# Input projection with standing tokens and strips for the samples, dealt places, and column halves for the last down weights

**Profile.** How to read it: one execution, slowest core, us unless ns; L and a number is a source line. 1 busy time by engine, 2 the same in 40 slices (tenths; PEclk the granted TensorE clock), 3 DMA queues, 4 the chain that set the end, 5 groups by cost and what they waited for, 6 DMA issues and landing times.

```text
span 1042.1 us, 10934 instructions
## 1 busy us (share of the span) xinstructions
PE 943.4 (91%) x4761; PEld 555.5 (53%) x4761; DVE 265.5 (25%) x378; ACT 141.9 (14%) x325; POOL 46.5 (4%) x85
## 2 busy tenths in 40 slices
PE   4999999999989999999977899997889778997984
PEld 3777777777766666777754334432343223432331
DVE  2004989882143330101133101100011100111001
ACT  4111112121124441000010010001000010100100
POOL 3000010101110000000000000000000000000000
PEclk9999999999999999999987999999999899998998
DMA  9964599964958997419438999999999999999991
GB/s 310 375 223 167 193 404 401 361 233 155 316 210 340 351 360 286 150 42 411 192 143 338 381 373 422 421 422 421 422 422 421 421 421 421 421 422 421 421 401 48
DMA packets 80020, 340.29 MB, mean 327 GB/s; under 512 B 7202, under 2 KB 11148, under 8 KB 54446
## 3 DMA queue, kind: packets, MB, share of 16 engines
q1 hardware_dynamic: 60239, 296.45, 71.6%
q10 hardware_dynamic: 15808, 33.84, 8.8%
q0 software_dynamic: 3920, 9.25, 2.5%
HBM read 329.71 MB, written 12.24 MB: 328 GB/s over the span
## 4 chain that ended last, share of the span: by engine, by line
PE 75%; DMA 21%; DVE 1%; ACT 1%; issue 1%; POOL 0%; SPq 0%; ACTq 0%; POOLq 0%; DVEq 0%
PE PS L860 71%; DMA ring<-in_w_up 8%; DMA ring<-in_w_gate 4%; DMA aux<-in_w_down 2%; DMA aux<-in_w_up 2%; DMA ring<-in_w_down 2%; DMA small<-in_small 1%; PE PS L889 1%; PE PS L875 1%; PE PS L925 1%; DMA x_scr<-Z 1%; DMA X<-x_scr,pidx 1%; PE PS L1123 1%; DVE Z L1711 0%; DVE HT L1711 0%
## 5 line engine op out<-in xcount | busy, mean ns | idle before, releaser
L860 PE MATMUL PS<-HT,ring 128*128 128x288 f32 x1536 | 382.9, 408 | 0.7 <-issue 0.6
L860 PEld LDWEIGHTS PS<-HT,ring 128*128 128x128 f32 x1536 | 288.1, 190 | 86.7 <-issue 9.5
L860 PE MATMUL PS<-ring,Z 128*64 128x512 f32 (+2 forms) x912 | 242.0, 591 | 25.7 <-DMA ring<-in_w_up 7.2
L860 PEld LDWEIGHTS PS<-ring,Z 128*64 128x64 f32 (+1 forms) x912 | 83.9, 142 | 150.4 <-issue 144.4
L860 PE MATMUL PS<-ring,HT 128*64 128x512 f32 x416 | 116.7, 616 | 10.3 <-DMA ring<-in_w_up 6.2
L860 PE MATMUL PS<-aux,Z 128*64 128x512 f32 (+2 forms) x208 | 72.5, 524 | 3.5 <-ACT aux L795 1.4
L860 PEld LDWEIGHTS PS<-ring,HT 128*64 128x64 f32 x416 | 37.2, 142 | 69.4 <-issue 69.2
L860 PE MATMUL PS<-Z,X 128*128 128x256 f32 x128 | 41.5, 458 | 11.0 <-DMA X<-x_scr,pidx 5.3
L860 PEld LDWEIGHTS PS<-Z,X 128*128 128x128 f32 x128 | 32.8, 325 | 27.5 <-issue 13.0
L686 ACT ACTIVATE aux<-PS 128x288 f32<-128x288 f32 x32 | 13.1, 410 | 227.1 <-PE PS L860 227.1
L1771 DVE TENSOR_TENSOR Z<-Z,PS 128x512 f32<-128x512 f32 x8 | 5.5, 688 | 146.7 <-PE PS L860 146.7
(11 more groups left out here) (211 smaller groups left out, 574.0 us busy)
## 6 DMA issues: line engine op xcount, KB each, us to landing
ring<-in_w_gate SPq DMA_DIRECT2D x27, 2048.0 KB, 21.6
ring<-in_w_up SPq DMA_DIRECT2D x25, 2048.0 KB, 20.9
ring<-in_w_down SPq DMA_DIRECT2D x23, 2048.0 KB, 22.5
ring<-in_w_in ACTq DMA_DIRECT2D x12, 2048.0 KB, 17.2
ring<-in_w_o SPq DMA_DIRECT2D x8, 2048.0 KB, 13.0
ring<-in_cache_v SPq DMA_DIRECT2D x8, 1536.0 KB, 7.6
ring<-in_cache_v SPq DMA_DIRECT2D x32, 384.0 KB, 8.5
aux<-in_w_gate SPq DMA_DIRECT2D x5, 2048.0 KB, 25.3
```

What stands on the lines that cost most here:

```text
L860: return pe.matmul(out, lhsT, rhs, start=start, stop=stop, skip_group_check=True)
```

**Timings so far.**

| what | value |
|---|---|
| median of 3 runs | 1043.04 us (1042.38 to 1043.97) |
| the profiled execution | 1043.99 us, its span 1042.1 us |
| PE busy | 943.4 us (91%) |
| DVE, ACT, POOL busy | 265.5, 141.9, 46.5 us |
| chain that ended last | PE 75%, DMA 21% |
| w_in, one load of 2 MB, issue to landing | 17.2 us (median) |
| DMA queue q0 (software) | 3920 packets, 9.25 MB, 2.5% of the 16 engines' span |
| HBM read, written | 329.71 MB, 12.24 MB |

**Task.**

```python
z = _rms_norm(x, ln1_w) @ w_in                 # (288, 2048) @ (2048, 4096) -> q | k | v | u
attn = merge of three dilated window attentions(q, k, v, cache_k, cache_v)
pool, _ = _pool_mix(u, prefix, start, w_pool, pool_scale)
x = x + concat(attn, pool) @ w_o
# _hier_moe, h = _rms_norm(x, ln2_w)
g_top = argmax(h @ w_rg + b_rg)                # one of 4 groups for each token
top_v, top_i = lax.top_k(le_g, 2)              # two of the group's 4 experts
a, b = einsum('nd,edf->nef', h, w_gate), einsum('nd,edf->nef', h, w_up)
y = einsum('nef,efd->nd', silu(a) * b * gates, w_down)
```

**Change tried.** There are three parts. In the projection the tokens stand in TensorE and the 512 weight columns of a tile move: two chunks of 128 tokens with 16 products each, and for the 32 sample tokens 16 products dealt over four strips of 32 output columns, whose four partial sums ScalarE copies to SBUF and one product with a folding matrix adds. The results come out with tokens on the partitions, so there are no transposes back. In the routing, an empty place of a group gets the row index 288, past the bound, so that it is neither gathered nor scattered, and place 16 e' + e goes to partition 8 e + e' instead of 16 e' + e. For the last pair of experts the down weights come in column halves, and the combining of columns 0 to 1023 stands ahead of the product that needs the last weights.

```diff
     for k, (t0, n) in enumerate(CHUNKS):
-        r[:, 5 * P + k] = t0 + np.arange(P)
+        r[:, 5 * P + k] = TOK - t0 - np.arange(P)
         r[:n, 5 * P + 3 + k] = 1.0
...
     v_new = KT[:, :]
-    zTs = zT[:, :].rearrange("p (b t) -> p b t", b=2)
-    dT = [zTs, ring[:, 3, 3 * AW:3 * AW + 2 * TOK].rearrange("p (c t) -> p c t", t=TOK)]
+    part, fold = zT[:, 0:TILE], aux[:, 3776:3776 + NS]
+    dT = [zT[:, :].rearrange("p (b t) -> p b t", b=2), ring[:, 3, 3 * AW:3 * AW + 2 * TOK].rearrange("p (c t) -> p c t", t=TOK)]
     v_tile = [ring[:, 2 * n:2 * n + 2, :].rearrange("p a n -> p (a n)")[:, 0:7 * AW].rearrange(
...
         sp.dma_start(T, bass.AP(g_scr.tensor, 0, [[1, P], [384, H], [1, 256]])).then_inc(T_in, 16)
-        sp.wait_ge(proj_done, 28)
+        sp.wait_ge(proj_done, 21)
         values(0)
-        sp.wait_ge(proj_done, 32)
+        sp.wait_ge(proj_done, 24)
         values(1)
...
                 half = q % 2
-                if not pieces:
+                if last and k == 3 and q >= 4:
+                    dst = slots[n].rearrange("p (f n) -> p f n", n=D // 2)
+                    r = pieces - 1
+                    sp.dma_start(dst[:, 2 * r:2 * r + 2, :], src[:, 2 * r:2 * r + 2, half * D // 2:(half + 1) * D // 2]
+                                 ).then_inc(landed[n] if r else piece_in[q - 3], 16)
+                elif not pieces:
                     sp.dma_start(dst, src[:, half * 2:half * 2 + 2, :]).then_inc(landed[n], 16)
...
-        def block_out(i, q, done, turn0):
-
-            act.wait_ge(done, 8 * i + (q + 1))
-            act.wait_ge(zT_turned, 8 * i + (8 * turn0 + q + 1))
-            act.activation(zTs[:, q % 2, :], PS[:, q % 2, 0:TOK], ACT.Copy).then_inc(zT_moved, 1)
+        def chunk_out(n, k, bank, done, count):
+
+            m = CHUNKS[k][1]
+            act.wait_ge(done, count)
+            act.activation(z[0:m, k, n * TILE:(n + 1) * TILE], PS[0:m, bank, :], ACT.Identity,
+                           scale=stat[0:m, 8 + k:9 + k]).then_inc(z_moved, 1)
...
         for g in range(32):
-            i, q = g // 8, g % 8
-            block_out(i, q, proj_done, 0)
+            nb, r = g // 4, g % 4
+            if r == 1:
+                if nb == 7:
+                    for n in range(2):
+                        act.wait_ge(near_out[n], 16 * 4 * DEC_B // 2)
+                chunk_out(nb, 0, 0, proj_done, 3 * nb + 1)
+                act.wait_ge(proj_done, 3 * nb + 2)
+                act.activation(part, PS[:, 2, :], ACT.Copy).then_inc(part_moved, 1)
+            if r == 2:
+                if nb == 0:
+                    act.wait_ge(xT_stored, 16 * 4)
+                chunk_out(nb, 2, 3, fold_done, nb + 1)
+            if r == 3:
+                chunk_out(nb, 1, 1, proj_done, 3 * nb + 3)
             if g == 0:
...
                                   xT[:, 4 * n:4 * n + 4, :]).then_inc(xT_stored, 16)
-            if g == 4:
-                act.wait_ge(xT_stored, 16 * 4)
-            if g == 31:
-                for n in range(2):
-                    act.wait_ge(near_out[n], 16 * 4 * DEC_B // 2)
-            if q in (4, 7):
-                par = q // 7
-                act.wait_ge(zT_turned, 8 * i + (4 * par + 6))
-                for k, (t0, m) in enumerate(CHUNKS):
-                    act.activation(z[0:m, k, (2 * i + par) * TILE:(2 * i + par + 1) * TILE],
-                                   PS[0:m, 2 + k, :], ACT.Identity, scale=stat[0:m, 8 + k:9 + k]).then_inc(z_moved, 1)
             if g == 8:
...
                 near_scores((g - 12) // 2)
-            if q in (3, 7) and i < 3:
-                load_columns(act, w_in_t, (2 * i + 2 + q // 7) * TILE, q // 7)
+            if r == 3 and nb < 6:
+                load_columns(act, w_in_t, (nb + 2) * TILE, nb % 2)
             if g == 21:
...
-        def column_block(i, q):
-
-            def turn_block(q):
-                pe.wait_ge(zT_moved, 8 * i + (q + 3))
-                if q % 4 == 0:
-                    pe.wait_ge(z_moved, 6 * i + (3 * (q // 4) + 3))
-                for k, (t0, m) in enumerate(CHUNKS):
-                    ins = pe.transpose(PS[0:m, 2 + k, (q % 4) * P:(q % 4 + 1) * P], zTs[:, q % 2, t0:t0 + m], eye)
-                ins.then_inc(zT_turned, 1)
-
-
-            pe.wait_ge(zT_moved, 8 * i + (q + 1))
-            for half in range(2):
-                s = 2 * (q // 4) + half
-                if q % 4 == 0:
-                    pe.wait_ge(landed[s], 16 * i + 16)
-                w = ring[:, s, :].rearrange("p (c n) -> p c n", n=TILE)
+        def column_part(n, r):
+
+            halves = [ring[:, 2 * (n % 2) + h, :].rearrange("p (c n) -> p c n", n=TILE) for h in range(2)]
+
+            def tokens(k, bank, half):
+
+                t0, m = CHUNKS[k]
                 for c in range(8):
                     cc = half * 8 + c
-                    ins = mm(PS[:, q % 2, 0:TOK], w[:, c, (q % 4) * P:(q % 4 + 1) * P], hT[:, cc, :],
-                             cc == 0, cc == DC - 1)
-            ins.then_inc(proj_done, 1)
-            if q:
-                turn_block(q - 1)
-            if q == 7:
-                turn_block(7)
+                    ins = mm(PS[0:m, bank, :], hT[:, cc, t0:t0 + m], halves[half][:, c, :], cc == 0, cc == DC - 1)
+                return ins
+
+            if r == 0:
+                if n:
+                    pe.wait_ge(z_moved, 3 * n + 1)
+                pe.wait_ge(landed[2 * (n % 2)], 16 * (n // 2) + 16)
+                tokens(0, 0, 0)
+            elif r == 1:
+                pe.wait_ge(landed[2 * (n % 2) + 1], 16 * (n // 2) + 16)
+                tokens(0, 0, 1).then_inc(proj_done, 1)
+                if n:
+                    pe.wait_ge(part_moved, n)
+                else:
+                    pe.wait_ge(xT_kept, 12)
+                for cc in range(DC):
+                    j = 32 * (cc % 4)
+                    ins = mm(PS[j:j + NS, 2, :], hT[:, cc, SEQ:TOK], halves[cc // 8][:, cc % 8, :],
+                             cc < 4, cc >= DC - 4)
+                ins.then_inc(proj_done, 1)
+            elif r == 2:
+                if n:
+                    pe.wait_ge(z_moved, 3 * n + 3)
+                else:
+                    pe.wait_ge(fold_ready, 1)
+                tokens(1, 1, 0)
+                pe.wait_ge(part_moved, n + 1)
+                mm(PS[0:NS, 3, :], fold, part, True, True).then_inc(fold_done, 1)
+            else:
+                tokens(1, 1, 1).then_inc(proj_done, 1)
...
                 pe.wait_ge(ppt_moved, i)
-            else:
-                pe.wait_ge(zT_moved, 2 + 32)
             for par in range(2):
...
                 at = [slot_of(it, k, 8 + 2 * half + e) for e in range(2)]
-                split = last and k == 3
-                if split:
-                    pe.wait_ge(piece_in[1 + half], 32)
-                else:
-                    for n, count in at:
-                        pe.wait_ge(landed[n], count)
+                for n, count in at:
+                    pe.wait_ge(landed[n], count)
                 w = [slots[n].rearrange("p (f n) -> p f n", n=D) for n, _ in at]
                 for g in range(8):
-                    f, q = (g % 2, g // 2) if half and not split else (g // 4, g % 4)
-                    if split and g == 4:
-                        for n, count in at:
-                            pe.wait_ge(landed[n], count)
+                    f, q = (g % 2, g // 2) if half else (g // 4, g % 4)
                     ff = half * 2 + f
...
                 ins.then_inc((d0_used, down_done)[half], 1)
+
+            def down_columns(half, piece):
+
+                k = 3
+                if half == 0 and piece == 0:
+                    pe.wait_ge(hidT_moved, it * 4 + (k + 1))
+                    pe.wait_ge(out_moved, it * 16 + 4 * k)
+                at = [slot_of(it, k, 8 + 2 * half + e) for e in range(2)]
+                if piece == 0:
+                    pe.wait_ge(piece_in[1 + half], 32)
+                else:
+                    for n, count in at:
+                        pe.wait_ge(landed[n], count)
+                w = [slots[n].rearrange("p (f n) -> p f n", n=D // 2) for n, _ in at]
+                for qq in range(2):
+                    q = 2 * half + qq
+                    for f in range(2 * piece, 2 * piece + 2):
+                        for e in range(2):
+                            ins = mm(PS[64 * e:64 * e + 64, 3 + q, :], HIDT[:, f, 64 * e:64 * e + 64],
+                                     w[e][:, f, qq * TILE:(qq + 1) * TILE], f == 0, f == 3)
+                            if half and q == 2 and f == 0 and e == 0:
+                                ins.then_inc(d0_used, 1)
+                    if piece:
+                        ins.then_inc(down_part if q < 3 else down_done, 1)
...
                     turn_hidden(k)
-                    down(k, 0)
-                    down(k, 1)
-                    for q in range(4):
-                        combine_late(q)
+                    down_columns(0, 0)
```

(36 more changed lines are left out.)

**Predicted.** The prediction took TensorE in the input projection, the weight stream from about 625 us on and a serial tail as bounds. Projection 9, routing 7 and tail 4 made 20 us off, so 1023 us, range 1013 to 1033.

**Effect.** The kernel needs nearly the same time, 0.3% less.

| | before | with the change |
|---|---|---|
| median of 13 runs | 1043.04 us (1040.91 to 1044.51) | 1040.14 us (1034.72 to 1045.41) |
| ratio | | 0.997, 95% interval 0.9957 to 0.9983 |
| span of the profiled execution | 1042.1 us | 1038.8 us |

What follows compares the result with a forecast made beforehand.

Steps and rivals of the forecast that it cites:

- The other two parts, worth 11 us by the forecast: Routing and tail: the forecast took 7 us off for the routing and 4 us off for the tail.
- A block of 128 columns costs 8.29 us in the old form: Projection: a plain block takes 8.29 us start to start, 7.96 of it passes, so a tile of four 33.2 us.
- the 8 us that the loop over the tiles was to save: Projection: a tile turned round costs 1.0 us less, 8 us over eight tiles.
- A tile of the new form costs 32.2 us: Projection: 27.5 us for token products, 3.8 for the samples' strips and 0.86 for the fold make 32.2 us a tile.
- The strips of 32 output columns overlap: Projection: the samples' 16 products on four column strips should take 3.8 us a tile.
- 42 was forecast for that case: Projection, strips not overlapping: a tile takes 42 us, the kernel ends near 1103 us; slower had chance 0.04.
- The end of the stage is 1 us shorter: End of projection: the last tile ends on one copy instead of transposes and three copies, 1 us more saved.
- The 9 us pass on, since VectorE's work ends in time: Projection: VectorE's key work should still end ahead of its reader, so the 9 us saved pass on.
- Five transfers in the saturated stream lose 56 rows each, as empty places of the routing are no longer moved, 5.5 us: Routing: three scatters and two gathers each lose on average 56 rows of 8 KB, together 2.3 MB, 5.5 us.
- The first gather is 1.5 us shorter: Routing: the first gather, which TensorE waits for, was put at 1.5 us shorter.
- The tail loses 4 us: Tail: two combines ahead of the landing save 1.5 us, no scatter ahead of the last 1.6, fewer rows 1.

**Why the prediction was wrong.**

The forecast was 1023 us, 20 less than before. The measured time is 1040.14 us against 1043.04. The direction was right, but most of the sum was not there.

**Main cause.** The new form of the projection costs nearly what the old one did: 32.41 us for a tile of 512 columns against 32.69. It saved 2.2 us over eight tiles and 2.2 us at the end of the stage, and then lost 4.6 us in the profiled execution, where TensorE waited 3.0 us for a load of near keys (the latest keys of a sample's cache, which TensorE turns between the parts of the projection) and worked at half clock behind it. With seven of the eight near-key loads left out the changed kernel took 1036.05 us (ratio 0.9911, interval 0.9893 to 0.9930), while the same edit left the kernel before where it was (0.9999). With the projection as the only change it was 1041.04 us (0.9973, interval 0.9959 to 0.9988), so it carries nearly all of what there is. The other two parts, worth 11 us by the forecast, gave ratios of 0.9998 (the places of the routing) and 0.9989 (the column halves of the last down weights) alone, neither clear of 1.

Step by step:

- *A block of 128 columns costs 8.29 us in the old form.* This failed first, and it was the costliest misreading. The block it was read from, at 248.94 us, lies behind the turning of the new keys and does not follow its own kind. Of the blocks that follow each other, each takes 7.76 + 0.33 = 8.09 us. Times four and times eight, the 0.20 us are 6.4 of the 8 us that the loop over the tiles was to save. The wait for the last block's copy, 0.65 us in every two tiles, was left out and hid part of it: a tile cost 32.69 us, not 33.2 and not 32.36, and the term was 4 us too large over eight tiles.
- *A tile of the new form costs 32.2 us.* Nearly right: 32.41, 2 us more over eight tiles. The passes of 512 columns follow each other every 0.43 us: 27.5 us for 64 of them, 3.4 for the strips, 0.9 for the fold, 31.8 in all. The other 0.6 us, by the distances of ScalarE's copies (3.61, 8.07 and 7.00 us where the passes alone make 3.43, 7.72 and 6.86), lie in the four changes a tile between wide products and the narrow ones of the samples. The samples, 32 tokens of 288, cost 3.61 us on the strips and about 1 more with the fold that adds the four partial sums; as columns of the old form they were a ninth of 4 x 7.76 us, 3.4 us. What the transposes had cost (1.3 us a tile) went there.
- *The strips of 32 output columns overlap.* Right: the samples' 16 products took 3.61 us on four strips and 13.85 us with all on one, which made a tile 82.03 - 39.34 = 42.7 us (42 was forecast for that case) and the kernel 1121.32 us. By the Trainium skill, page "TensorE: Matmul & The Clock Gate", section "Measured speedup vs the span model", three column tiles of 32 outputs and 512 columns ran 2.38 times as fast as one after the other. The trace agrees that such tiles overlap, and with four of them in fp32 it shows 3.84.
- *The end of the stage is 1 us shorter.* Under-sized: 3.0 us from the last product to the next stage became 0.8.
- *The 9 us pass on, since VectorE's work ends in time.* No wait for VectorE's work appeared, but another reader was overlooked: TensorE itself, which turns the near keys between the parts. At the place where it waited, the old form needed the load 17.6 us after its issue and the load took 16.0. The new form has a short and a long pair of parts and needed it after 15.2 us, and the load took 18.3, 2.8 us behind the landing of a 2 MB w_in load issued ahead of it on the same queue. Either shift alone would have cost under 1 us (an estimate: 16.0 - 15.2 and 18.3 - 17.6). A change in the grain of the main work moved both the deadline and the landing of a side task that the change does not mention.
- *Clock behind the wait*, a term the forecast did not have. The granted clock was 1.00 up to the wait of 3.0 us and 0.50 (1.2 GHz) in the 3 us behind it. By the Trainium skill, page "TensorE: Matmul & The Clock Gate", section "Part 1: The HAM clock gate (the "warmup" mystery)", the gate follows how busy TensorE has been lately; the trace agrees. With the projection as the only change, 2.8 us of waiting left the clock at 1.00, so this loss does not come in every execution.
- *Five transfers in the saturated stream lose 56 rows each, as empty places of the routing are no longer moved, 5.5 us.* Wrong in full: none of the five lost a row. The old index of an empty place was already past the bound in every scatter, and the gathers of the third and fourth groups read their rows from the scatter's list. The third group's gather moved 0.86 MB before and after. Only the first two gathers had moved full sets (1.05 MB each, afterwards 0.70 and 0.33), and they come ahead of the stream. The bound of the indirect DMAs, 287, against a spare row's index of 288 and more, would have told this.
- *The first gather is 1.5 us shorter.* 0.5 us: 6.12 to 5.61 (with only the projection changed 6.35, with only the places 5.89). Its time is mostly not its bytes, since a third of them went.
- *The tail loses 4 us.* About 1 us, and not clear of the noise. Two of the four combining products did move ahead of the last weights, and the first half scatter is issued at 1023.33 us instead of 1029.72. But the chain now starts at the landing of the last but one pair of pieces, with 11.08 us of TensorE behind it and no further wait, where 6.44 us followed the last landing. From the last landing to the last scatter's issue 9.0 us became 7.6. From the last whole w_up load to the last scatter the old tail took 38.7 us in two profiled executions and 40.3 in two others, the new one 37.8, 38.1, 38.6 and 39.4. The pieces of 4 KB rows took 1.75 to 2.44 us to issue instead of 0.43, and the engines moved 369 GB/s instead of 421 between 990 and 1000 us. That this cost time is not shown: with the down weights as the only change the issues were as slow (1.40 to 2.51 us), and the rate stayed at 409 GB/s or more from 980 to 1010 us.
- *The value stage*, 1.5 us shorter in the profiled execution, is not put down to the change. Its first stretch takes 4.7 us there, with a granted clock of 1.00 between 305 and 320 us; 6.2 us before, 6.3 with the new projection alone and also 6.3 with only the places changed, all three at 0.89; and 8.0 with the near-key loads left out, at 0.77.

What stays open is how the 3 us divide to better than 1 us, since single executions of one kernel differ by more than that, and why the near-key load took 2 us longer in the new form.

**What to carry to other kernels.**

Take the cost of a repeated unit from many repetitions, here 65.37 us for eight blocks, and never from one pair of rows beside other work: an error of 2.5% in the block was 6.4 of the 8 us claimed for the loop. Before a saving in bytes is counted, read from the queue's own rows what each transfer moved before, since a bound may already leave out what seems to be moved. When the grain of the main loop changes, list every task that is interleaved with it on a fixed count and compare the shortest new gap, not the mean, with the longest time of its load in the trace: 15.2 us against 16.0 would have shown a wait here, though not its size.

**What was not expected of the hardware.**

- Strips of 32 output columns with different weights and different moving data overlap 3.84 times out of 4, in fp32 with two passes each (3.61 us against 13.85).
- A wait of 3.0 us cost 4.6: the clock was granted at 0.50 from 159 to 162 us, behind it. A wait of 2.8 us at the same place, with only the projection changed, left the clock at 1.00.
- A load of 512 KB took 18.3 us where the six others of the same execution took 3.5 to 7.6; it landed 2.8 us behind a 2 MB load that had been issued 18 us ahead of it on the same queue. In two other profiled executions it landed 2.5 and 2.7 us behind it.
- A gather that leaves out its empty rows moves fewer bytes in the same number of packets: 144 packets with 1.05 MB before and with 0.33 MB after.
- In the whole change with the near keys loaded once, the projection's first passes of 512 columns were 0.85 us apart for some 4 us, as at half clock, though the granted clock of that stretch reads 1.00. In the timeline of TensorE's weight loads:

```profile
25.27 0.34 PEld L863 LDWEIGHTS PS<-ring,HT 128*128 128x128 f32 x1 [0.52 <-issue]
26.12 0.34 PEld L863 LDWEIGHTS PS<-ring,HT 128*128 128x128 f32 x1 [0.52 <-issue]
...
28.21 0.19 PEld L863 LDWEIGHTS PS<-ring,HT 128*128 128x128 f32 x1 [0.24 <-issue]
```

```profile
24.00:28.00 4.00, 4.00 (x6) 1.00 1.05 386
```

  The first chunk of tokens was done 39.57 - 23.40 = 16.2 us after the projection's first product there, and after 37.16 - 23.13 = 14.0 in the whole change: 2.1 us more, nearly as much as the whole change gives. The old form had it too: with only the down weights changed the first two blocks took 41.50 - 23.59 = 17.9 us instead of 15.8, again at a granted clock of 1.00. One profiled execution is not enough to read a difference of this size.
